# A two-block decoder kernel: a norm of its own for the memory input, one root and one scaling pass moved to later blocks, and the first two stick-breaking steps put among the projections

**Profile.** One profiled execution on the slowest core, in us unless ns is written; L12 is line 12 of the kernel. 1 busy time (PEld: TensorE's weight loads), 2 busy tenths in 40 slices (PEclk: granted clock), 3 DMA queues, 4 the chain that ended last, 5 costly groups with the idle time before them and its releaser, 6 DMA issues.

```text
span 2079.4 us, 26164 instructions
## 1 busy us (share of the span) xinstructions
PE 2001.0 (96%) x10448; PEld 1634.4 (79%) x10448; DVE 1048.8 (50%) x1448; ACT 781.3 (38%) x1170; POOL 249.4 (12%) x324
## 2 busy tenths in 40 slices
PE   7999999999999899999999999999789999999997
PEld 5876788888888766778888888787679778888885
DVE  5337553433454777755343435736674355343344
ACT  4126442322342316654232324466642234232231
POOL 0010000000002215530000000085500300000000
PEclk9999999999999999999999999999999999999998
DMA  5220122222224330002222222221124122222221
GB/s 193 101 81 1 61 102 101 90 92 101 101 86 138 133 110 2 2 22 101 101 87 99 98 101 81 87 101 52 42 95 168 41 81 92 91 102 101 101 84 59
DMA packets 29554, 180.97 MB, mean 87 GB/s; under 512 B 4689, under 2 KB 5841, under 8 KB 8849
## 3 DMA queue, kind: packets, MB, share of 16 engines
q1 hardware_dynamic: 27072, 173.47, 23.4%
q0 software_dynamic: 1952, 6.03, 1.0%
q10 hardware_dynamic: 432, 0.11, 0.0%
HBM read 172.78 MB, written 2.10 MB: 84 GB/s over the span
## 4 chain that ended last, share of the span: by engine, by line
PE 88%; DVE 6%; ACT 3%; issue 2%; POOL 1%; DMA 0%; DVEq 0%; ACTq 0%
PE ps L400 25%; PE ps L402 25%; PE ps L401 25%; PE ps L1208 2%; PE ps L1244 2%; PE ps L1225 2%; DVE w_lo L386 1%; PE ps L636 1%; PE ps L622 1%; ACT w_hi L381 1%; ACT leftT L675 1%; DVE f_probs L1060 1%; PE ps L768 1%; PE ps L746 0%; DVE rstd L341 0%
## 5 line engine op out<-in xcount | busy, mean ns | idle before, releaser
L400 PE MATMUL ps<-h_hi,w_hi 128*128 128x512 f32 x1264 | 497.1, 393 | 16.2 <-DVE h_lo L277 11.9
L381 ACT ACTIVATE w_hi<-w_raw 128x2048 fp32r<-128x2048 f32 x160 | 305.5, 1910 | 533.7 <-PE ps L402 525.4
L401 PE MATMUL ps<-h_lo,w_hi 128*128 128x512 f32 x1264 | 493.7, 391 | 0.0
L402 PE MATMUL ps<-h_hi,w_lo 128*128 128x512 f32 x1264 | 493.6, 391 | 0.0
L386 DVE TENSOR_TENSOR w_lo<-w_raw,w_hi 128x2048 fp32r<-128x2048 f32 x160 | 369.4, 2309 | 195.5 <-ACT w_hi L381 195.2
L400 PE MATMUL ps<-o_hi,w_hi 128*128 128x512 f32 x1024 | 400.1, 391 | 6.8 <-DVE o_lo L850 2.5
L401 PE MATMUL ps<-o_lo,w_hi 128*128 128x512 f32 x1024 | 398.5, 389 | 0.0
L402 PE MATMUL ps<-o_hi,w_lo 128*128 128x512 f32 x1024 | 398.5, 389 | 0.0
L400 PEld LDWEIGHTS ps<-h_hi,w_hi 128*128 128x128 f32 x1264 | 238.5, 189 | 68.1 <-issue 17.8
L401 PEld LDWEIGHTS ps<-h_lo,w_hi 128*128 128x128 f32 x1264 | 238.5, 189 | 50.4 <-issue 1.2
L402 PEld LDWEIGHTS ps<-h_hi,w_lo 128*128 128x128 f32 x1264 | 238.4, 189 | 50.0
(11 more groups left out here) (276 smaller groups left out, 2031.5 us busy)
## 6 DMA issues: line engine op xcount, KB each, us to landing
w_raw<-in_wstream SPq DMA_DIRECT2D x160, 1024.0 KB, 4.8
x_res<-in_xT SPq DMA_DIRECT2D x4, 512.0 KB, 7.8
out_T<-x_res SPq DMA_DIRECT2D x8, 256.0 KB, 2.2
e_cmp<-kv_nat POOLq DMA_DIRECT2D x8, 128.0 KB, 6.2
k_slc<-kv_nat POOLq DMA_DIRECT2D x8, 128.0 KB, 2.7
k_win<-kv_nat POOLq DMA_DIRECT2D x8, 128.0 KB, 7.1
mem_in<-in_memT POOLq DMA_DIRECT2D x1, 1024.0 KB, 5.3
e_cmp<-kv_nat POOLq DMA_DIRECT2D x8, 127.8 KB, 6.7
```

Source lines behind the costliest of these rows:

```text
L381: act.activation(w_hi[:, par, :, :], w_raw[:, par, :, :], ACT.Copy).then_inc(hi_ready, 1)
L400: pe.matmul(o, l_hi, r_hi, start=first, stop=False)
L401: pe.matmul(o, l_hi, r_lo, start=False, stop=False)
L402: return pe.matmul(o, l_lo, r_hi, start=False, stop=last)
```

**Starting point.**

- time, median of 3 runs: 2082.45 us (2082.36 to 2083.5)
- time of the profiled execution: 2081.2 us
- span of its trace: 2079.4 us
- PE busy: 2001.0 us (96%), 10448 matmuls
- DVE busy: 1048.8 us (50%)
- ACT busy: 781.3 us (38%)
- POOL busy: 249.4 us (12%)
- mean granted clock of PE: 0.989 of full speed
- chain that ended last: PE 88%, DVE 6%, ACT 3%, issue 2%, POOL 1%

**Computes.**

```python
def rms_norm(x, g):
    return x * lax.rsqrt(jnp.mean(x * x, axis=-1, keepdims=True) + NORM_EPS) * g

def stick_breaking_attention(h, w_qkv, w_o):
    q, k, v = ...                                  # 16 heads of 64, from h @ w_qkv
    z = jnp.einsum('bqhd,bshd->bhqs', q_blk, k) * scale
    causal = key_pos[None, :] < t[:, None]
    log_1m = jnp.where(causal, jax.nn.log_sigmoid(-z), 0.0)
    excl = lax.cumsum(log_1m, axis=3, reverse=True) - log_1m
    a = jnp.where(causal, jnp.exp(jax.nn.log_sigmoid(z) + excl), 0.0)
    ...                                            # a @ v, then @ w_o

x = first_block(x, ...)        # h + attention(norm(h)), h + mlp(norm(h)), twice; ends in rms_norm(h, final_norm)
h = rms_norm_2(x, g_mix)       # second block: two roots of the same x in a row ("double" below)
x = x + mixed_attention(h @ w_in) @ w_out
x = x + cross_attention(rms_norm_2(x, g_cross), rms_norm_2(mem, g_mem), w_cq, w_ckv, w_co)
x = x + jnp.square(jax.nn.relu(rms_norm_2(x, g_mlp) @ w_up)) @ w_down
out = rms_norm_2(x, g_final)
```

**Modification.** Three parts. (1) The memory's norm becomes one of its own (`mem`): its eight tiles are split and squared in groups of 2, 3 and 3 behind the first three blocks of the residual stage, with semaphores and a scratch buffer of their own; its root is taken within the first block of the memory projection, and the root of `x` (`cross`) behind the second block. (2) For the double norm the PE sums come behind the second tile of the first projection block instead of behind the first tile; the reciprocal of the first block's final root and the eight `final1` scalings of `x`, which stood behind block 0, come behind block 3 (the reciprocal and two tiles) and block 4 (six tiles); the positions and the angle get buffers of their own, and the positions are loaded earlier. (3) Of stick-breaking, the transposes of the first values come behind projection block 9, the scores of step 0 behind block 10, those of step 1 between the two tiles of block 11, and their sigmoids and scans beside them, in buffers and banks of their own; the remaining steps follow the projections with the transposes of step 0 first. Left out of the diff are the new semaphores and a guard in a counter.

```diff
         v_tile = place("v_tile", [P, 2, S], at=NOFF)
+        left_early = place("left_early", [P, 2, 2, 5 * P], at=OOFF + 16 * KB)
+        v_early = place("v_early", [P, QT, P], at=OOFF + 26 * KB)
...
         rope_t = place("rope_t", [P, 2, S], at=NOFF)
-        rope_i = place("rope_i", [P, S], I32, at=NOFF)
+        angle = place("angle", [P, 2, S], at=OOFF + 8 * KB)
+        rope_i = place("rope_i", [P, S], I32, at=OOFF + 12 * KB)
...
         macc = place("macc", [P, MEM], at=AOFF)
+        msq = place("msq", [P, MEM], at=AOFF + 2 * KB)
...
             mix2=norm(b["in"] - 4, [x_split(gain12)], [(x, S, None, acc), (x, S, g_of("final1"), acc2)], "double"),
-            cross=norm(b["out"], [(mem, MEM, g_of("mem"), m_hi, m_lo), x_split(g_of("cross"))],
-                       [(mem, MEM, None, macc[:, :]), (x, S, None, acc)], "memory"),
+            mem=norm(None, [], [], "memory"),
+            cross=norm(b["out"], [x_split(g_of("cross"))], [(x, S, None, acc)], "T"),
...
                 act.wait_ge(tile_free, 4 + 2 * k["first"] + t + 1)
-            if name == "cross":
-                act.wait_ge(mem_landed, 16)
...
+        def scalar_memory(act, first, n):
+            for t in range(first, first + n):
+                act.wait_ge(mem_landed, 16)
+                act.activation(m_hi[:, t, :], mem[:, t, :], ACT.Copy, scale=g_of("mem")[:, t:t + 1]).then_inc(mem_hi, 1)
+                wait(act, mem_added, t - 1)
+                act.activation((macc if t == 0 else msq)[:, :], mem[:, t, :], ACT.Square).then_inc(mem_squared, 1)
+        def vector_memory(dve, first, n):
+            for t in range(first, first + n):
+                dve.wait_ge(mem_hi, t + 1)
+                dve.scalar_tensor_tensor(out=m_lo[:, t, :], in0=mem[:, t, :], scalar=g_of("mem")[:, t:t + 1], in1=f32(m_hi[:, t, :]),
+                                         op0=ALU.mult, op1=ALU.subtract).then_inc(mem_split, 1)
+                dve.wait_ge(mem_squared, t + 1)
+                if t > 0:
+                    wait(dve, mem_added, t - 1)
+                    dve.tensor_tensor(macc[:, :], macc[:, :], msq[:, :], ALU.add).then_inc(mem_added, 1)
+        MEMORY_TILES = {0: (0, 2), 1: (2, 3), 2: (5, 3)}
         def tensor_root(pe, name):
...
             wait(pe, std_ready, k["i"])
-            pe.wait_ge(acc_ready, k["a1"])
-            mm = pe.matmul(ps[:, 4, :], ones[:, :], acc, start=True, stop=True)
-            columns, tokens = acc, QT
+            if k["parts"] == "memory":
+                pe.wait_ge(mem_added, KT - 1)
+                columns, tokens = macc, 2
+            else:
+                pe.wait_ge(acc_ready, k["a1"])
+                mm = pe.matmul(ps[:, 4, :], ones[:, :], acc, start=True, stop=True)
+                columns, tokens = acc, QT
...
                 pe.matmul(ps[:, 5, 0:MEM], ones[:, :], macc[:, :], start=True, stop=True)
-                columns, tokens = macc, 2
...
                 root(mrstd[:, :], ps[:, 5, 0:MEM])
-                root(rcol[:, 0:2], ps[:, 6, 0:2])
+                root(rcol[:, 0:2], ps[:, 6, 0:2]).then_inc(std_ready, 1)
+                return
...
             dve.wait_ge(std_ready, k["i"] + 1)
-            if k["parts"] == "double":
-                dve.reciprocal(sq, sq)
-            if k["parts"] == "memory":
-                dve.reciprocal(mrstd[:, :], mrstd[:, :])
...
                 dve.reciprocal(rcol[:, 0:n], rcol[:, 0:n])
-            dve.reciprocal(rstd[:, :], rstd[:, :]).then_inc(rstd_ready, 1)
+            r = mrstd if k["parts"] == "memory" else rstd
+            dve.reciprocal(r[:, :], r[:, :]).then_inc(rstd_ready, 1)
...
-        def vector_place(dve, name, root):
-            for t in range(KT):
+        def vector_final1(first, n):
+            def run(dve):
+                if first == 0:
+                    dve.reciprocal(sq, sq).then_inc(final1_ready, 1)
+                    dve.wait_ge(final1_ready, 1)
+                vector_place(dve, "final1", sq, first, n)
+            return run
+        def vector_place(dve, name, root, first=0, n=KT):
+            for t in range(first, first + n):
...
-        def tensor_block_T(pe, blk, par, r_hi, r_lo, n, ready=None, tiles=(0, 1), root=None, order=tuple(range(KT)), last=None):
+        def tensor_block_T(pe, blk, par, r_hi, r_lo, n, ready=None, tiles=(0, 1), root=None, order=tuple(range(KT)), last=None, inner=None):
...
             for j in tiles:
+                if inner is not None and j == 1:
+                    inner(pe)
...
                 mm.then_inc(tile_done, 1)
-                if root is not None and j == 0:
+                if root is not None and j == (NORMS[root]["parts"] == "double"):
...
                     scalar_tile(act, name, 2 * q + j)
+                if name == "cross" and q in MEMORY_TILES:
+                    scalar_memory(act, *MEMORY_TILES[q])
...
                     vector_tile(dve, name, t)
+                if name == "cross" and q in MEMORY_TILES:
+                    vector_memory(dve, *MEMORY_TILES[q])
...
+        EARLY = 2
+        def left_of(k):
+            return left_early[:, k, :, :] if k < EARLY else left[:, k % 3, :, :]
+        def steps_of(p):
+            return v_early if p == 0 else v_steps[:, p % 2, :, :]
+        def score_bank(k):
+            return 4 if k < EARLY else 0
         def tensor_sb(pe):
-            pe.wait_ge(const_landed, 16 * len(CONSTS))
-            pe.wait_ge(tile_free, 4 + 2 * b["sb_o"])
             def scores(k):
...
                     t, at, w = segment(k, i)
-                    wait(pe, k_left, 2 * (k - 1) + i + 1)
+                    if k != EARLY:
+                        wait(pe, k_left, 2 * (k - 1) + i + 1)
...
                         r = slice(HD * e, HD * e + HD)
-                        mm = pe.matmul(ps[:, 2 * i + e, 0:w], sb_qk[r, p, P * t:P * t + P], sb_qk[r, PAIRS + p, 0:w],
+                        mm = pe.matmul(ps[:, score_bank(k) + 2 * i + e, 0:w], sb_qk[r, p, P * t:P * t + P], sb_qk[r, PAIRS + p, 0:w],
...
                         mm = pe.transpose(flat[:, 4 * S + P * (5 * e + n):4 * S + P * (5 * e + n) + P],
-                                          left[:, k % 3, e, at:at + P], ident[:, :])
+                                          left_of(k)[:, e, at:at + P], ident[:, :])
...
                     for e in (0, 1):
-                        mm = pe.matmul(ps[HD * e:HD * e + HD, 7, P * t:P * t + P], v_steps[:, p % 2, j, HD * e:HD * e + HD],
+                        mm = pe.matmul(ps[HD * e:HD * e + HD, 7, P * t:P * t + P], steps_of(p)[:, j, HD * e:HD * e + HD],
...
-            for m in range(STEPS):
-                scores(m)
-                if m == 0:
-                    pe.wait_ge(k_v, PAIRS)
-                    for j in range(QT):
-                        mm = turn_values(0, j, 4 * S + P * j)
-                    mm.then_inc(k_first, 1)
-                if m >= 3:
+            def first_values(pe):
+                pe.wait_ge(const_landed, 16 * len(CONSTS))
+                pe.wait_ge(k_v, 1)
+                for j in range(QT):
+                    mm = turn_values(0, j, 4 * S + P * j)
+                mm.then_inc(k_first, 1)
+            def first_scores(pe):
+                pe.wait_ge(tile_free, 4 + 2 * (b["sb_qkv"] + 8))
+                pe.wait_ge(k_begun, 1)
+                scores(0)
+            def rest():
+                pe.wait_ge(k_left, 2 * EARLY)
+                pe.wait_ge(k_v, 2)
+                turn(0)
+                pe.wait_ge(tile_free, 4 + 2 * b["sb_o"])
+                scores(2)
+                for m in range(EARLY + 1, STEPS):
+                    scores(m)
                     values(m - 3)
-                if m == 2:
-                    pe.wait_ge(k_begun, 1)
-                if m >= 2:
+                    if m == EARLY + 1:
+                        pe.wait_ge(k_v, PAIRS)
                     turn(m - 2)
-            values(STEPS - 3)
-            turn(STEPS - 2)
-            pe.wait_ge(k_left, 2 * STEPS)
+                values(STEPS - 3)
+                turn(STEPS - 2)
+                pe.wait_ge(k_left, 2 * STEPS)
             def second():
...
                 turn(STEPS - 1)
-            return {3: second, 7: lambda: values(STEPS - 1)}
+            return first_values, first_scores, lambda pe: scores(1), rest, {3: second, 7: lambda: values(STEPS - 1)}
...
                     act.wait_ge(k_s, 2 * k + i + 1)
-                    act.activation(left[:, k % 3, :, at:at + w], ps[:, 2 * i:2 * i + 2, 0:w], ACT.Sigmoid,
+                    bank = score_bank(k) + 2 * i
+                    act.activation(left_of(k)[:, :, at:at + w], ps[:, bank:bank + 2, 0:w], ACT.Sigmoid,
...
             def copy_first():
                 act.wait_ge(k_first, 1)
-                act.activation(v_steps[:, 0, :, :].rearrange("p a b -> p (a b)"), ps[:, 4, :], ACT.Copy).then_inc(k_begun, 1)
+                act.activation(v_early[:, :, :].rearrange("p a b -> p (a b)"), ps[:, 4, :], ACT.Copy).then_inc(k_begun, 1)
```

(95 more changed lines are left out.)

**After the run.** New time over old: 0.9962, so close to no change.

| | before | after |
|---|---|---|
| median of 6 runs | 2082.89 us (2081.4 to 2083.6) | 2074.91 us (2072.88 to 2077.25) |
| ratio, 95% interval | | 0.9962 (0.9952 to 0.9972) |
| the profiled execution's own time | 2081.2 us | 2075.61 us |
| its span | 2079.4 us | 2073.8 us |

What follows compares the result with a forecast made beforehand. PE, busy 96% of the span, was taken as the bound, so only its idle time could be won: 4.3 + 2.6 + 1.2 = 8.1 us, from 2082.45 to 2074.3 us, range 2071.0 to 2078.5.

Steps and rivals of the forecast that it cites:

- Memory norm: Before cross attention: PE's waits of 2.6, 2.1 and 0.6 us should all end, 5.3 us, net 4.3 us.
- 1 us given back: In the memory projection: the moved 3.33 us reciprocal of x's root delays a weight split, a new wait of about 1 us.
- Double norm: In its projection: PE's waits of 1.9 us for the combined squares and 0.7 us for w_lo go, 2.6 us.
- DVE has idle time behind blocks 3 and 4: In the double norm's projection: idle DVE time there, so the whole 2.6 us was counted.
- the 0.7 us wait for a weight split: In the double norm's projection: w_lo is late because a reciprocal and eight scalings precede it on DVE; 0.7 us to win.
- The strongest way to the other side: Late output projection weight splits (three blocks, 3 us each) plus 4 us for rotations: 13 us lost, about 2087 us; slower: 0.03.
- Stick-breaking: At its start: idle gaps of 0.88 and 0.30 us go, 1.2 us; the work moved ahead costs PE the same time.
- part of which may return: In stick-breaking: some of the 1.2 us may come back because step 3 closely follows step 2's sigmoid; no size given.
- I expect no change of the granted clock.: Whole kernel: PE's granted clock stays the same, as PE is as busy as before.

**Why the sum came out right, and which of its terms were wrong.**

The change moved three pieces of work in a kernel whose TensorE (PE) is busy 96% of the time, and made it 8.0 us faster (2082.89 to 2074.91 us, interval 5.8 to 10.0 us); 8.1 us had been forecast. The main cause is the memory's norm in front of cross attention: that part alone took 5.8 us off (2076.73 against 2082.56 us). Before, PE's first matmuls on the memory waited 2.6 us for the last memory tile, because each was handled together with a tile of `x`; then 2.1 us for the last squares of `x`, and 0.6 us for a weight split.

- **Memory norm, forecast 5.3 us of waits less 1 us given back.** Right in mechanism, and a little small: the stage is 4.8 us shorter. The waits fell from 5.3 to 2.0 us. One of the two new waits for the weight split was forecast at 1 us (0.8 us measured, behind the moved reciprocal of 3.35 us); the other, 1.2 us, was not: with TensorE no longer waiting, the block after comes sooner than ScalarE and VectorE split its weights. On the other side there was a gain that the sum did not have: the waits had cost TensorE its clock as well. It stood at half (1.2 GHz) for a part of 1542 to 1548 us, mean 0.72, worth some 1.5 us (4.8 us of the stage less 3.3 us of waits). In all three traces with the old order of this stage there is such a fall, 3.4 us long in two and twice that in the third; in the five with the new order there is none.
- **Which of its two moves does it.** The forecast took both moves together, the memory's tiles ahead and the later root of `x`. With the memory's tiles ahead but `x`'s root back in block 0 the kernel took 2075.88 us against 2082.83 us, the same gain within the intervals. Of the 2.1 us wait for `x`'s squares 1.0 us was left, and the stage was 0.5 us longer. The tiles had kept VectorE and ScalarE so busy that `x`'s own squares were late too; taking the tiles out of the way ends most of both waits.
- **Double norm, forecast 2.6 us.** Wrong. This part alone gave 2083.59 against 2082.56 us, ratio 1.0003 (0.9994 to 1.0013). The 1.9 us for the sums did go. The failed step was "DVE has idle time behind blocks 3 and 4": VectorE was idle for 5.95 us behind block 4 of the kernel before, and six scalings of `x` fit there only at the 0.67 us each (5.38 us for eight) that they had cost behind block 0. There GpSimd was idle; in the new place it is rotating queries and keys. Six scalings took 10.34 us, 1.72 us each, and the weight split behind them 3.35 us (2.65 us for this block before, 2.29 us where GpSimd is idle); TensorE waited 3.48 us for it, and its clock fell to half, up to another 1.7 us. A second step failed too: the forecast laid the 0.7 us wait for a weight split to the reciprocal and the scalings behind block 0. It stood at the fifth block, whose split of 2.65 us, beside a busy GpSimd, had waited for ScalarE's high part; 0.4 us of it stayed. With GpSimd's operations cut to 8 columns, the same six took 4.06 us, the split 2.28 us, and neither wait was left (one run, 2069.33 us; most of the rotation is left out of its result). So the cause is shown, not only argued: VectorE and GpSimd slow each other. GpSimd's own operations, 1.28 us when alone, took up to 3.35 us then. The reciprocal behind block 3, which reads one tensor while GpSimd works, kept its time (3.34 us), and so did the operations that take one input from PSUM (0.68 us). The Trainium skill, GPSIMD Engine Reference, Specifications, says that GpSimd shares its interfaces to SBUF with VectorE and that they contend when a VectorE instruction has two inputs in SBUF. The traces agree: of the operations named here, those that read two SBUF tensors are slowed, the others not.
- **What the right place would have been.** With the same eight scalings two behind each of four blocks the longest of those waits was 0.6 us, and the kernel took 2071.65 us, 3.3 us under the changed kernel (on another occasion; their intervals overlap, and the traces give 3.2 us from this projection to the end of the output projection). The strongest way to the other side that the forecast named did not come: no wait for a weight split stands in the output projection, where the memory's tiles now are, and TensorE's waits in the mixed attention kept their sizes, so slow rotations cost nothing there. The contention showed at the scalings themselves.
- **Stick-breaking, forecast 1.2 us, "part of which may return".** 0.8 us in the traces of all four kernels that have it. Two sizes were off: three waits at the start are gone, of 0.88, 0.30 and 0.48 us, and the forecast had not counted the third; and the return that it named but put at nothing is 0.90 us, before the scores of step 3, which wait for the sigmoid of step 2. Alone this part timed 2.6 us faster, interval 0.4 to 4.6 us; the rest over 0.8 us isn't explained.
- **"I expect no change of the granted clock."** Wrong in detail. The mean is the same (0.989 and 0.990), but the mean hides it: one fall to half for 3.4 us costs up to 1.7 us, as much as the smaller terms of the sum.

So the total came out right with luck. The double norm's part brought nothing instead of 2.6 us, and the other two, forecast at 4.3 and 1.2 us, made up for it in the times: alone they took off 5.8 us (interval 3.5 to 8.3) and 2.5 us (0.4 to 4.6). The three parts timed alone sum to 5.8 + 2.5 - 0.6 = 7.7 us, by their ratios, near the 8.0 us of all three together. The trace of the changed kernel shows less in the three changed stages, 4.84 + 0.81 + 0.28 = 5.9 us. The two executions traced are 5.6 us apart, not 8.0: the one before was 1.7 us under its median, the changed one 0.7 us over. Which clock falls make up that difference isn't shown.

**What to carry to other kernels.**

When TensorE waits for the last tile of a side input, look at what shares the loop with that tile: handling it earlier, by itself, ended most of two waits here. Before moving VectorE work into one of its idle gaps, look at what GpSimd does in that gap; an operation that reads two tensors from SBUF took 1.72 us instead of 0.67 us beside it, and two per gap fitted where six did not. Before a wait is laid to the work ahead of it, find in the timeline the instruction that it ended with. Price a TensorE wait of two microseconds and more as possibly its own length plus 1.7 or 3.4 us of half clock.

**What the runs showed of the hardware that was not expected.**

The granted clock of TensorE fell from 2.4 to 1.2 GHz after waits, mostly in pieces that cost 1.5 to 1.7 us or twice that, and the same wait did not always bring one. The wait of 1.9 us for the double norm's sums was followed by a half clock in the profiled execution of the kernel before (mean 0.57 from 1320 to 1328 us, 3.4 us lost). In the traces of the three other kernels with the same wait the clock stayed whole; here is one, the memory's part alone:

```profile
1322.00:1332.00 10.00, 9.64 (x43) 7.50 (x44) 7.91 (x5) 3.20 (x5) 0.00 (x0) 1.00 0.29 105
```

Its stage of blocks 100 to 108 (the double norm's projection) took 94.1 us against 96.5 us, with the same code. But all three lost that again in the mixed attention behind it, with the same code too: there the clock fell to half three times, and never in the kernel before, and the stretch took 2.3 to 2.5 us longer. The two stretches together differ from the kernel before's by 0.1 us at most. The Trainium skill, TensorE: Matmul & The Clock Gate, What's actually happening, says that the array gets half or all of its clock pulses by how busy it has been lately, and that the moment of a transition varies from run to run. The traces agree on the two levels, and here it also varies whether a fall comes at all. Stretches whose code is unchanged came out 2.3 to 2.5 us shorter or longer by it, so a term under 2 us is read from the waits in the trace, and over the stretch behind as well, and not from one pair of times.
